# Weights cast to bf16 in DRAM ahead of use and loaded by SyncE, with four gather buffers, in a hybrid convolution and mixture-of-experts kernel

## The chip, the cores and the metric

The program runs on the 8 cores of one Trainium2 chip. Each core takes one prompt sequence of 2048 tokens and 16 decoding sequences of 4 tokens, 2112 tokens in all, and all cores read the same weights; no data goes from core to core. The metric is the device time in microseconds of the slowest core.

## The reference

One layer of a decoder trunk, with model width 1024. What is computed, cut short:

```python
mod = silu(c) @ w_ada + b_ada                  # 6 x 1024 per sequence: shift, scale, gate, twice
h = rmsnorm(x) * (1 + sc1) + sh1
b_a, c_a, h_a, v_b, g_b, mg_a, mg_b = split(h @ w_in)          # 4608 columns
y_a = (b_a * dwconv3(c_a * h_a)) @ w_out_a
y_b = silu(layernorm(dwconv31(v_b * sigmoid(g_b)) + bias)) @ w_out_b
x = x + gt1 * ((sigmoid(mg_a) * y_a + sigmoid(mg_b) * y_b) @ w_o)
h2 = rmsnorm(x) * (1 + sc2) + sh2
x = x + gt2 * moe(h2)          # top group of 4, top 2 of its 4 experts; 16 SwiGLU experts of width 256
y = rmsnorm(x)
```

The weights come as float32 in DRAM; the matmuls run in bf16.

## The kernel before

Every engine's program is written out by hand, with waits on counted marks such as `("mod", 12)` or `("y", ex, 3, 1)`. Tokens are held transposed (channels on partitions) in five passes: four of 448 tokens and a last one of 320 with the decoding tokens. Weights are in blocks of [128, 2048]: 1.05 MB in f32, 0.52 MB in bf16.

Stage one runs until about 298 us. The first modulation blocks and the projections of all passes for the long convolution come first, then the short convolution of pass 0, then the long convolution (16 groups, L494), for which `ub` is turned into `uT` through SP's DMAs (the marks `remap_in`), then the short convolutions of passes 1 to 4. Between the projections of passes 1 to 3 TensorE computes the later modulation blocks 8 to 23, one `mod(hb)` each (L388), from four buffers `ring`. The normalised result of the long convolution goes back to channel order through `zb` (`remap_out`).

Stage two, 298 to 667 us, goes over the passes: gates (`wg`), `woa`, `wob`, the merge, the output weights `wo` (L624). Beside pass i the second norm, the router and the ranks of pass i - 1 are worked out. SP stores the residual `x2s` (L1630) and the bf16 token rows `h2rows` (L1609, from two buffers `hrow`) and loads the next `xb`; GpSimd scatters the token numbers into `slotid` (L1497). `x2s` must have landed before VectorE writes over `xb` (L1139).

The expert stage, 667 to 942 us, goes over 16 experts of 416 slots. For each, GpSimd gathers the token rows by index into `xsb` (L1522, four indirect DMAs per expert, two buffers), TensorE turns them (L649), runs the hidden products with `wA` and `wB` (L661, L665) and the output with `wC` (L678), and SP stores `yslots` (L1645). Five sets of weight buffers exist. A last stage gathers the two expert rows per token, adds, normalises and stores.

All weight loads are GpSimd's, since they turn f32 into bf16: SP's queue is a hardware queue that copies, GpSimd's the software queue (q0), in which its DMAs stand in the order of issue. In the expert stage its program goes: gathers of expert ex + 2 (wait for the turned rows of ex), wait for the last output matmul of ex, three weight loads of expert ex + 5, and so on.

Of the kernel before, what the change touches and what calls it, by code (L numbers as in the profile page):

```python
# [9 lines left out]
BF16 = mybir.dt.bfloat16  # L10
# [95 lines left out]
def program(known):  # L106
# [38 lines left out]
    ys_d = nc.dram_tensor("yslots", [NE * CAP, D], BF16).ap()  # L145
    x2_d = nc.dram_tensor("x2s", [128, NDC * NT], F32).ap()
# [9 lines left out]
    with es:  # L156
# [123 lines left out]
        xsb = [al("xsb%d" % i, [TP, 4, 1024], BF16, off=aU + 8192 * i) for i in range(2)]  # L280
# [34 lines left out]
        def mod_block(hb):  # L315

            return (early[hb - 4], landed("early", hb - 4)) if 4 <= hb < 8 else (ring4[hb % 4], landed("ring", hb % 4))
# [55 lines left out]

        N2_SQ, N2_SS, N2_APPLY, N2_RT, N2_LTR, N2_ROUTE, N2_RANK, N2_SLOTS = 0, 5, 8, 17, 19, 20, 27, 28

        def tensor(pe):
# [262 lines left out]
            def ex_turn(ex):  # L640
                s = ex % 2
# [775 lines left out]
        def gpsimd(pool):  # L1417
# [6 lines left out]
            def load_mod(hb):  # L1424
                wt, there = mod_block(hb)
                if hb >= 8:
                    on.wait_ge(mm, ("mod", hb - (8 if hb < 12 else 4)))
                pool.dma_start(out=flat(wt), in_=w_ada_d[hb]).then_inc(*there.mark(hb))

# [24 lines left out]
            halo(PASSES[0])  # L1454
            on.wait_ge(mm, ("cvbs", 15))
            for hb in range(8, 12):
                load_mod(hb)
# [6 lines left out]
            for hb in range(12, 16):  # L1464
                load_mod(hb)
            halo(PASSES[1])
            for hb in range(16, 22):
                load_mod(hb)
# [3 lines left out]
            for g in range(4):  # L1472
                on.wait_ge(landed("remap_out", g), 0)
            for hb in range(22, 24):
                load_mod(hb)
            for i in range(4):
                pool.dma_start(out=flat(wo[i]), in_=w_o_d[i]).then_inc(*landed("wo", i).mark(0))
            for i in range(2):
                on.wait_ge(mm, ("mod", 20 + 2 * i))
                pool.dma_start(out=flat(woa[i]), in_=w_oa_d[i]).then_inc(*landed("woa", i).mark(0))  # L1480
                on.wait_ge(mm, ("mod", 21 + 2 * i))
                pool.dma_start(out=flat(wob[i]), in_=w_ob_d[i]).then_inc(*landed("wob", i).mark(0))
            halo(PASSES[3])

            def load_expert(ex):
                slot = ex % NWS
                done = landed("expert", slot)
                pool.dma_start(out=flat(wA[slot]), in_=w1_d[ex]).then_inc(*done.mark(ex))
                pool.dma_start(out=flat(wB[slot]), in_=w3_d[ex]).then_inc(*done.mark(ex))
                pool.dma_start(out=flat(wC[slot]), in_=w2_d[ex]).then_inc(*done.mark(ex))  # L1490
# [9 lines left out]
            for P in PASSES[1:]:  # L1500
                if P.idx == LAST:
                    on.wait_ge(mm, ("gate", 3, 1, 7))
                    for h in range(2):
                        on.wait_ge(landed("x2st", 3, h), 0)
                    load_expert(0)
                    load_expert(1)
                    on.wait_ge(mm, ("ya", 3, 7))
                    load_expert(2)
                ids_out(PASSES[P.idx - 1])
            on.wait_ge(mm, ("gate", LAST, 1, 7))  # L1510
            load_expert(3)
            load_expert(4)
# [3 lines left out]
            def load_slots(ex):  # L1516
                for r in range(2):
                    on.wait_ge(landed("rows", r), NTT - 1 - (NTT - 1 - r) % 2)
                on.wait_ge(landed("idt"), 0)
                on.wait_ge(mm, ("exT", ex - 2, 3) if ex >= 2 else ("yb", LAST, 7))  # L1520
                for t in range(4):
                    pool.indirect_dma_start(out=xsb[ex % 2][:, t, :], out_offset=None, in_=rows_d[:, :], in_offset=bass.IndirectOffsetOnAxis(ap=idt[0:TP, ex, t:t + 1], axis=0),  # L1522
                                            bounds_check=bound_t, oob_is_err=False).then_inc(*landed("slots", ex % 2).mark(ex))

            load_slots(0)
            load_slots(1)
            for ex in range(NE):
                if ex + 2 < NE:
                    load_slots(ex + 2)
                if ex + NWS < NE:  # L1530
                    on.wait_ge(mm, ("y", ex, 3, 1))
                    load_expert(ex + NWS)
# [18 lines left out]
        def sync(sp):  # L1551
# [38 lines left out]
            for rnd in range(2):  # L1590
                for g in range(4):
                    on.wait_ge(landed("remap_in", rnd, g), 0)
            for g in range(4):
# [16 lines left out]

            for g in range(4):
                on.wait_ge(landed("remap_out", g), 0)
            load_xr(PASSES[0])
            sp.dma_start(out=nbs_d[:, 0:26 * 64], in_=sb_d[:, 4 * 64:30 * 64]).then_inc(*landed("out", "nbs0").mark(0))
# [4 lines left out]
            sp.dma_start(out=nbs_d[:, 26 * 64:30 * 64], in_=nbs_t[:].rearrange("p a b c -> p (a b c)")).then_inc(*landed("out", "nbs").mark(0))  # L1619
            for P in PASSES:  # L1620
                i = P.idx
                if i:
                    rows_out(PASSES[i - 1])
                if i < LAST:
# [354 lines left out]
```

## Time and profile before

| | us |
|---|---|
| median of three runs | 1048.71 (1047.54 to 1109.14) |
| the profiled execution | 1045.57 |
| span of its slowest core (core 6) | 1043.5 |
| busy in it: TensorE, VectorE, ScalarE, GpSimd | 754.4, 456.6, 338.7, 206.4 |

| queue | MB | share of 16 DMA engines over the span |
|---|---|---|
| q0, GpSimd's | 74.29 | 40.9% |
| q1, SP's | 67.40 | 24.3% |

A busy time is the sum over an engine's instructions. The MB of a queue are counted where they are written, so a load that turns f32 into bf16 counts with half of what it reads. In a stage table the columns are: stretch and its length, busy us of TensorE's matmuls and weight loads, VectorE, ScalarE and GpSimd with numbers of instructions, granted TensorE clock as a share of full, mean share of the DMA engines, GB/s. In a timeline the columns are start, duration, engine, line, operation, out<-in and count, with the idle time before it and what ended that in brackets. A DMA's row in a timeline is its issue, not its transfer.

### The profile page before, as it was taken

What the parts mean: (1) busy time and instruction counts of PE and PEld (TensorE: products, weight loads), DVE (VectorE), ACT (ScalarE), POOL (GpSimd) and SP (SyncE); (2) the same over time, 40 slices, a digit from 0 to 9 for tenths busy, and PEclk for the clock granted to TensorE, in tenths of its full rate; (3) what the DMA queues carried; (4) which work ended last, traced back from release to release, by engine and by line L of the source; (5) the groups of instructions that cost most, each with busy time, mean ns of one, the idle gap of its engine ahead of it and who ended that gap; (6) DMA issues with size and microseconds to landing.
All of it is one profiled execution on the core that took longest, in us unless ns stands there. A gap on an engine that the chain in (4) does not pass through costs nothing.

```text
span 1043.5 us, 14536 instructions; the slowest of 8 cores (1019.9 to 1043.5 us)
## 1 busy us (share of the span) xinstructions
PE 754.4 (72%) x4975; PEld 430.8 (41%) x4982; DVE 456.6 (44%) x1029; ACT 338.7 (32%) x557; POOL 206.4 (20%) x253
## 2 busy tenths in 40 slices
PE   0488899979799999899888822486285585792652
PEld 0233454445464545354354512254153343451541
DVE  1346436463134474553645534144052333341666
ACT  1467325643122435334345151022021121221331
POOL 2300000201200002020021302542242242303730
PEclk9998999989899999999899855598697788896666
DMA  9999210599990107229038994378998997754685
GB/s 183 208 251 145 62 23 1 84 197 208 191 196 1 71 1 102 76 41 136 1 42 167 149 105 111 100 160 195 237 184 174 170 177 159 156 171 120 188 302 227
DMA packets 52977, 142.69 MB, mean 137 GB/s; under 512 B 16898, under 2 KB 27010, under 8 KB 49698
## 3 DMA queue, kind: packets, MB, share of 16 engines
q0 software_dynamic: 26752, 74.29, 40.9%
q1 hardware_dynamic: 26146, 67.40, 24.3%
q8 instruction: 43, 0.70, 0.3%
q14 instruction: 36, 0.29, 0.1%
HBM read 153.74 MB, written 36.42 MB: 182 GB/s over the span
## 4 chain that ended last, share of the span: by engine, by line
PE 41%; DMA 34%; DVE 9%; issue 6%; POOL 5%; ACT 3%; DVEq 0%; SPq 0%; another core or an unknown queue 0%; ACTq 0%; POOLq 0%
PE ps_all L409 17%; DMA xsb<-h2rows,idt 14%; DMA x2s<-xb 6%; PE ps_all L678 4%; DMA ring<-w_ada 4%; DMA early<-w_ada 3%; DMA h2rows<-hrow 3%; PE ps_all L494 3%; POOL xsb L1522 2%; PE ps_all L649 2%; DVE xb L1139 2%; PE ps_all L624 2%; PE ps_all L608 2%; PE ps_all L598 2%; PE ps_all L701 1%
## 5 line engine op out<-in xcount | busy, mean ns | idle before, releaser
L409 PE MATMUL ps_all<-hT,w1b 128*128 128x448 bf16 (+1 forms) x800 | 159.4, 360 | 15.4 <-ACT hT L736 11.4
L409 PE MATMUL ps_all<-hT,wg 128*128 128x448 bf16 (+1 forms) x640 | 127.6, 354 | 4.9 <-ACT sig L828 4.9
L649 PE MATMUL ps_all<-identB,xsb 104*128 104x104 bf16 x512 | 40.1, 247 | 108.0 <-DMA xsb<-h2rows,idt 99.4
L409 PEld LDWEIGHTS ps_all<-hT,w1b 128*128 128x128 bf16 x800 | 80.4, 102 | 86.8 <-issue 30.0
L1497 POOL DMA_INDIRECT slotid<-tok,six x38 | 36.6, 963 | 297.3 <-DVE six L1261 135.8
L917 ACT ACTIVATE yrow<-ps_all 104x512 bf16<-104x512 f32 x64 | 38.2, 597 | 160.5 <-PE ps_all L678 160.5
L409 PEld LDWEIGHTS ps_all<-hT,wg 128*128 128x128 bf16 x640 | 64.0, 102 | 59.4 <-issue 10.2
L649 PEld LDWEIGHTS ps_all<-identB,xsb 104*128 104x128 bf16 x512 | 34.4, 118 | 115.7 <-issue 113.3
L1522 POOL DMA_INDIRECT xsb<-h2rows,idt x64 | 70.3, 1099 | 42.9 <-issue 24.5
L1361 DVE COPY hE<-ps_all 128x832 bf16<-128x832 bf16 x64 | 36.3, 587 | 96.8 <-PE ps_all L649 95.2
L828 ACT ACTIVATE sig<-ps_all 128x448 bf16<-128x448 f32 (+1 forms) x80 | 40.9, 518 | 110.0 <-PE ps_all L409 98.3
L624 PE MATMUL ps_all<-merged,wo 128*128 128x448 bf16 (+1 forms) x320 | 60.5, 350 | 13.8 <-ACT hrow L856 12.2
L678 PE MATMUL ps_all<-wC,aT 128*104 128x512 bf16 x256 | 64.4, 409 | 0.8 <-DVE aT L1368 0.8
L1383 DVE CAST yrow<-ps_all 104x512 bf16<-104x512 f32 x64 | 44.2, 691 | 20.2 <-PE ps_all L678 20.2
L661 PE MATMUL ps_all<-hE,wA 128*128 128x416 bf16 x256 | 51.6, 345 | 0.9 <-DVE hE L1361 0.9
L665 PE MATMUL ps_all<-hE,wB 128*128 128x416 bf16 x256 | 51.1, 343 | 0.0
L1368 DVE TENSOR_TENSOR aT<-ps_all,slb 128x416 bf16<-128x416 f32 x32 | 18.9, 592 | 72.6 <-PE ps_all L665 72.6
L1544 POOL DMA_INDIRECT gat<-yslots,six x38 | 39.7, 1044 | 50.6 <-DMA yslots<-yrow 39.3
L624 PEld LDWEIGHTS ps_all<-merged,wo 128*128 128x128 bf16 x320 | 31.5, 100 | 41.1 <-issue 15.5
L1107 DVE TENSOR_TENSOR mtmp<-ps_all,sig 128x448 f32<-128x448 f32 (+1 forms) x40 | 23.8, 596 | 54.7 <-PE ps_all L598 49.4
L701 PE MATMUL ps_all<-dgA,gat 112*128 112x112 bf16 x224 | 22.0, 279 | 33.2 <-DMA gat<-yslots,six 27.1
L678 PEld LDWEIGHTS ps_all<-wC,aT 128*104 128x104 bf16 x256 | 34.2, 139 | 25.0 <-issue 7.4
(215 smaller groups left out, 1143.0 us busy)
## 6 DMA issues: line engine op xcount, KB each, us to landing
yslots<-yrow SPq DMA_DIRECT2D x16, 832.0 KB
ring<-w_ada POOLq DMA_DIRECT2D x20, 512.0 KB, 12.4
wA<-w POOLq DMA_DIRECT2D x16, 512.0 KB, 12.0
wB<-w POOLq DMA_DIRECT2D x16, 512.0 KB, 16.5
wC<-w POOLq DMA_DIRECT2D x16, 512.0 KB, 22.0
xs<-xT SPq DMA_DIRECT2D x4, 1792.0 KB, 13.4
xb<-xT SPq DMA_DIRECT2D x4, 1792.0 KB, 17.1
x2s<-xb SPq DMA_DIRECT2D x8, 896.0 KB, 18.9
```

The lines of the kernel that those rows point to most:

```text
L409: x = pe.matmul(PS(b, P.n), wt[:, kc, j * 128:(j + 1) * 128], hT[P.idx][:, kc, :], start=(kc == 0), stop=(kc == NDC - 1))
L624: x = pe.matmul(PS(b, P.n), wo[m // 2][:, kc, (m % 2) * 128:(m % 2 + 1) * 128], merged[:, kc, 0:P.n], start=(kc == 0), stop=(kc == NDC - 1))
L649: x = pe.transpose(pv[:, j * CAP + t * TP:j * CAP + (t + 1) * TP], xsb[s][:, t, (2 * q + j) * 128:(2 * q + j + 1) * 128], identB[0:TP, 0:TP])
L661: x = pe.matmul(PS(b1, CAP), wA[slot][:, kc, f * 128:(f + 1) * 128], hE[s][:, kc, :], start=(kc == 0), stop=(kc == NDC - 1))
L665: x = pe.matmul(PS(b3, CAP), wB[slot][:, kc, f * 128:(f + 1) * 128], hE[s][:, kc, :], start=(kc == 0), stop=(kc == NDC - 1))
L678: x = pe.matmul(ps_all[0:TP, b, :], aT_[s][:, f, t * TP:(t + 1) * TP], wC[slot][:, f, h * 512:(h + 1) * 512], start=(f == 0), stop=(f == 1))
L828: act.activation(out=dst, in_=PS(ring.bank["gate", P.idx, half, m], P.n), func=AF.Sigmoid).then_inc(*ad.mark(("gate", P.idx, half, m)))
L917: act.activation(out=yrow[ex % 2][:, t, 0:512], in_=ps_all[0:TP, ring.bank["y", ex, t, 0], :], func=AF.Copy).then_inc(*ad.mark(("y", ex, t)))
L1383: dve.tensor_copy(yrow[ex % 2][:, t, 512:1024], ps_all[0:TP, ring.bank["y", ex, t, 1], :]).then_inc(*vd.mark(("y", ex, t)))
L1497: pool.indirect_dma_start(out=idt_d[:, :], out_offset=bass.IndirectOffsetOnAxis(ap=six[k][0:rows, gt:gt + 1], axis=0), in_=tok[0:rows, gt: ...
L1522: pool.indirect_dma_start(out=xsb[ex % 2][:, t, :], out_offset=None, in_=rows_d[:, :], in_offset=bass.IndirectOffsetOnAxis(ap=idt[0:TP, ex ...
L1544: pool.indirect_dma_start(out=gat[i % 2][0:rows, ti, k, :], out_offset=None, in_=ys_d[:, :], in_offset=bass.IndirectOffsetOnAxis(ap=six[k] ...
```

## The change

Two tensors in DRAM are added: `wmix`, 24 blocks of bf16, and `wexp`, 48 blocks. GpSimd fills them with DMAs from DRAM to DRAM that turn f32 into bf16: `wmix` (modulation blocks 8 to 23, `w_o`, `w_out_a`, `w_out_b`) after `remap_in` has landed; `wexp` for experts 0 to 8 after `halo(PASSES[3])`, and for experts 9 to 11, 12 to 14 and 15 when the second gate matmul of passes 1, 2 and 3 is done. SP then loads every one of these blocks as bf16. The weights of modulation blocks 0 to 7, of the projections and of the gates are loaded as before. The gather buffers `xsb` become four, and gathers run four experts ahead.

```diff
+    wx_d = nc.dram_tensor("wexp", [3 * NE, 128, 2048], BF16).ap()
+    wm_d = nc.dram_tensor("wmix", [24, 128, 2048], BF16).ap()
...
-        xsb = [al("xsb%d" % i, [TP, 4, 1024], BF16, off=aU + 8192 * i) for i in range(2)]
+        NXS = 4
+        xsb = [al("xsb%d" % i, [TP, 4, 1024], BF16, off=o_) for i, o_ in enumerate((aU, aU + 8192, aS, aS + 8192))]
...
+        CASTS = {1: (9, 12), 2: (12, 15), 3: (15, 16)}
...
+            def cast_expert(ex):
+                for k, w_ in enumerate((w1_d, w3_d, w2_d)):
+                    pool.dma_start(out=wx_d[3 * ex + k], in_=w_[ex]).then_inc(*landed("cast", ex // 2).mark(3 * (ex % 2) + k))
...
             halo(PASSES[0])
+            for g in range(4):
+                on.wait_ge(landed("remap_in", 1, g), 0)
+            for k in range(24):
+                src = w_ada_d[8 + k] if k < 16 else w_o_d[k - 16] if k < 20 else (w_oa_d, w_ob_d)[k % 2][(k - 20) // 2]
+                pool.dma_start(out=wm_d[k], in_=src).then_inc(*landed("mix", k // 8).mark(k % 8))
             on.wait_ge(mm, ("cvbs", 15))
-            for hb in range(8, 12):
-                load_mod(hb)
             load_gate(7)
...
-            for i in range(4):
-                pool.dma_start(out=flat(wo[i]), in_=w_o_d[i]).then_inc(*landed("wo", i).mark(0))
...
             halo(PASSES[3])
+            for ex in range(0, 9):
+                cast_expert(ex)
...
             for P in PASSES[1:]:
-                if P.idx == LAST:
-                    on.wait_ge(mm, ("gate", 3, 1, 7))
-                    for h in range(2):
-                        on.wait_ge(landed("x2st", 3, h), 0)
-                    load_expert(0)
-                    load_expert(1)
-                    on.wait_ge(mm, ("ya", 3, 7))
-                    load_expert(2)
+                if P.idx < LAST:
+                    on.wait_ge(mm, ("gate", P.idx, 0, 2))
+                    for ex in range(*CASTS[P.idx]):
+                        cast_expert(ex)
                 ids_out(PASSES[P.idx - 1])
...
             for ex in range(NE):
-                if ex + 2 < NE:
-                    load_slots(ex + 2)
-                if ex + NWS < NE:
-                    on.wait_ge(mm, ("y", ex, 3, 1))
-                    load_expert(ex + NWS)
+                if ex + NXS < NE:
+                    load_slots(ex + NXS)
...
+            def load_mod(hb):
+                wt, there = mod_block(hb)
+                on.wait_ge(landed("mix", (hb - 8) // 8), 7)
+                on.wait_ge(mm, ("mod", hb - (8 if hb < 12 else 4)))
+                sp.dma_start(out=flat(wt), in_=wm_d[hb - 8]).then_inc(*there.mark(hb))
+
+            on.wait_ge(mm, ("cvbs", 15))
+            for hb in range(8, 18):
+                load_mod(hb)
...
+            for hb in range(18, 22):
+                load_mod(hb)
             for g in range(4):
                 on.wait_ge(landed("remap_out", g), 0)
             load_xr(PASSES[0])
+            on.wait_ge(landed("mix", 2), 7)
+            for i in range(4):
+                sp.dma_start(out=flat(wo[i]), in_=wm_d[16 + i]).then_inc(*landed("wo", i).mark(0))
+            for hb in range(22, 24):
+                load_mod(hb)
...
+                if i == LAST:
+                    on.wait_ge(mm, ("gate", 3, 1, 7))
+                    load_expert(0)
+                    load_expert(1)
+                    on.wait_ge(mm, ("ya", 3, 7))
+                    load_expert(2)
                 if i:
                     rows_out(PASSES[i - 1])
+                if i == LAST:
+                    on.wait_ge(mm, ("gate", LAST, 1, 7))
+                    load_expert(3)
+                    load_expert(4)
...
+                if ex + NWS < NE:
+                    on.wait_ge(mm, ("y", ex, 3, 1))
+                    load_expert(ex + NWS)
```

GpSimd's order from the first halo copy (`ua<-ua`) to that of pass 1, in the kernel before:

```order
29 L1452 COPY ua<-ua 128x4x2
30 L1428 DMA ring_93<-w_ada 128x2048
31 L1428 DMA ring_94<-w_ada 128x2048
32 L1428 DMA ring_95<-w_ada 128x2048
33 L1428 DMA ring_96<-w_ada 128x2048
34 L1431 DMA wg_137<-w_in 128x2048
35 L1431 DMA wg_135<-w_in 128x2048
```

The same place in the changed kernel, down to the expert casts:

```order
29 L1460 COPY ua<-ua 128x4x2
30 L1467 DMA wmix<-w_ada 16x16384 x16
31 L1467 DMA wmix<-w_o 16x16384 x4
32 L1467 DMA wmix<-w_out_a 16x16384
33 L1467 DMA wmix<-w_out_b 16x16384
34 L1467 DMA wmix<-w_out_a 16x16384
35 L1467 DMA wmix<-w_out_b 16x16384
36 L1439 DMA wg_137<-w_in 128x2048
37 L1439 DMA wg_135<-w_in 128x2048
38 L1439 DMA wg_132<-w_in 128x2048
...
43 L1460 COPY ua<-ua 128x4x2
44 L1436 DMA wexp<-w 16x16384 x36
```

The 24 casts stand where the first four `ring` loads stood, ahead of the gate weights `wg`; 36 expert casts (27 and 9 that are issued later, with a wait between) follow the last halo copy. A load has 128 rows, a cast 16.

SP's order at the end of stage one in the changed kernel, where before only the `zb` and `xb` transfers and the small stores stood:

```order
54 L1585 DMA ring_93<-wmix 128x2048
55 L1585 DMA ring_94<-wmix 128x2048
56 L1594 DMA zb<-zT 32x4x528 x16
57 L1585 DMA ring_95<-wmix 128x2048
58 L1585 DMA ring_96<-wmix 128x2048
59 L1585 DMA ring_93<-wmix 128x2048
60 L1585 DMA ring_94<-wmix 128x2048
61 L1601 DMA xb_147<-xT 128x3584
62 L1615 DMA wo_142<-wmix 128x2048
63 L1615 DMA wo_143<-wmix 128x2048
64 L1615 DMA wo_144<-wmix 128x2048
65 L1615 DMA wo_145<-wmix 128x2048
```

Blocks 22 and 23 follow the last row shown, and `woa` and `wob` follow them. The modulation loads have moved from GpSimd to SP, and `xb` and `wo` stand ahead of the last two.

GpSimd's order in the expert stage, first before and then changed:

```order
116 L1522 DMA xsb_188<-h2rows,idt 104x1024 x4
117 L1522 DMA xsb_189<-h2rows,idt 104x1024 x4
118 L1522 DMA xsb_188<-h2rows,idt 104x1024 x4
119 L1488 DMA wA_173<-w 128x2048
120 L1489 DMA wB_178<-w 128x2048
121 L1490 DMA wC_183<-w 128x2048
122 L1522 DMA xsb_189<-h2rows,idt 104x1024 x4
```

```order
85 L1512 DMA xsb_188<-h2rows,idt 104x1024 x4
86 L1512 DMA xsb_189<-h2rows,idt 104x1024 x4
87 L1512 DMA xsb_190<-h2rows,idt 104x1024 x4
88 L1512 DMA xsb_191<-h2rows,idt 104x1024 x4
89 L1512 DMA xsb_188<-h2rows,idt 104x1024 x4
```

Only gathers are left on GpSimd here; the three loads per expert stand on SP behind the `yslots` store.

## Rows read from the trace of the kernel before

**Rows 1.** The page of the profile, its first line.
```profile
span 1043.5 us, 14536 instructions; the slowest of 8 cores (1019.9 to 1043.5 us)
```

**Rows 2.** Stage table (columns as told above), five of its stretches.
```profile
157.00:192.00 35.00, 34.68 (x262) 17.36 (x266) 19.91 (x25) 18.01 (x28) 0.00 (x0) 1.00 0.00 1
...
348.00:410.00 62.00, 60.40 (x355) 31.68 (x353) 36.06 (x97) 29.78 (x45) 7.69 (x8) 1.00 0.25 38
410.00:478.00 68.00, 63.22 (x335) 31.68 (x333) 36.45 (x96) 28.63 (x43) 7.79 (x8) 0.95 0.40 73
...
667.00:942.00 275.00, 188.55 (x1258) 115.67 (x1256) 102.02 (x194) 53.67 (x93) 81.47 (x90) 0.83 0.82 175
```

**Rows 3.** Waits, 660 to 950 us: total us, times, longest.
```profile
PE ps_all L649 <- DMA xsb<-h2rows,idt: 99.4, 8, 23.3
```

**Rows 4.** Timeline of TensorE, the outputs of the last two experts.
```profile
920.20 3.62 PE L678 MATMUL ps_all<-wC,aT 128*104 128x512 bf16 x16
...
931.65 3.62 PE L678 MATMUL ps_all<-wC,aT 128*104 128x512 bf16 x16
```

**Rows 5.** Timeline of GpSimd in the expert stage.
```profile
719.01 0.59 POOL L1488 DMA_DIRECT2D wA<-w  x1 [15.53 <-PE ps_all L678]
...
721.01 1.13 POOL L1522 DMA_INDIRECT xsb<-h2rows,idt  x1 [0.30 <-issue]
...
725.27 1.08 POOL L1522 DMA_INDIRECT xsb<-h2rows,idt  x1 [0.30 <-issue]
```

**Rows 6.** Chain that ended last, in order of time: start, us, what.
```profile
725.27 30.63 DMA xsb<-h2rows,idt
```

**Rows 7.** DMA queues, 2 to 40 us: packets, MB, share of 16 engines.
```profile
q0 software_dynamic: 1210, 4.43, 70.5%
```

**Rows 8.** DMA queues, 667 to 942 us.
```profile
q0 software_dynamic: 9426, 29.75, 60.6%
q1 hardware_dynamic: 2187, 18.29, 21.3%
```

**Rows 9.** Timeline of SP, the last DMA of the remap.
```profile
154.52 0.60 SPq L1589 DMA_DIRECT2D uT<-ub  x1
```

**Rows 10.** DMA issues of SP: count, KB each, median us to landing.
```profile
uT<-ub SPq DMA_DIRECT2D x16, 16.0 KB, 1.8
...
nbs<-nbs_t SPq DMA_DIRECT2D x1, 128.0 KB, 11.9
...
nap<-nap_t SPq DMA_DIRECT2D x1, 4.0 KB, 8.7
```

**Rows 11.** Timeline of TensorE, the blocks it waited for.
```profile
229.78 0.58 PE L388 MATMUL ps_all<-scT,ring 128*128 128x17 bf16 x16 [6.49 <-DMA ring<-w_ada]
...
274.58 0.58 PE L388 MATMUL ps_all<-scT,ring 128*128 128x17 bf16 x16 [5.88 <-DMA ring<-w_ada]
```

**Rows 12.** The chain again, SP's stores in stage two.
```profile
394.71 4.82 DMA h2rows<-hrow
...
402.55 23.39 DMA x2s<-xb
...
467.91 26.20 DMA x2s<-xb
...
592.56 16.80 DMA h2rows<-hrow
```

**Rows 13.** Timeline of SP, the four row stores of passes 0 to 3.
```profile
393.80 7.49 SPq L1609 DMA_DIRECT2D h2rows<-hrow  x4
...
460.90 6.28 SPq L1609 DMA_DIRECT2D h2rows<-hrow  x4
...
529.46 13.07 SPq L1609 DMA_DIRECT2D h2rows<-hrow  x4
...
591.65 19.19 SPq L1609 DMA_DIRECT2D h2rows<-hrow  x4
```

**Rows 14.** DMA issues from 262 to 283 us: count, KB, us to landing.
```profile
xb<-xT SPq DMA_DIRECT2D x1, 1792.0 KB, 7.8
```

## What the change will do to the time

> **What bounds the kernel now.** I read the stage table first, then the waits of the expert stage, then its chain, then the DMA queues. The profiled core spans 1043.5 us [rows 1] and its execution took 1045.57 us, 3.1 us under the median of 1048.71, so a sum made on the trace is moved up by 3.1 at its end. The stage table [rows 2] shows one long stretch, 667 to 942 us, in which TensorE is busy for 188.55 of 275 us and the DMA engines for 0.82 of it: this is the expert stage, 16 experts in 275 us, 17.2 us each. The waits [rows 3] say what TensorE lacks: 99.4 us before the transposes of L649, for the gathered token rows `xsb`. The last two experts show the pace without that lack: the output matmuls of L678 start at 920.20 and 931.65 [rows 4], 11.45 us apart. Sixteen of these are 183 us.
>
> Why the gathers are late is in GpSimd's order [rows 5]. At 719.01 GpSimd issues three weight loads (L1488 to L1490), and then the four gathers of a later expert; the last of them, issued at 725.27, lands 30.63 us later [rows 6]. Both use the software queue. The loads wait for `("y", ex, 3, 1)`, so the gathers behind them are also issued late, and they then stand behind 3 MB of f32 weights.
>
> **The price of a transfer.** Between 2 and 40 us that queue carries almost only weight loads that read 1.05 MB of f32 and write 0.524 MB of bf16: 4.43 MB in 70.5% of 38 us [rows 7], 165 GB/s by what is written, 330 GB/s by what is read. One cast load is 0.524/165 = 3.2 us of the 16 engines. In the expert stage [rows 8] SP's queue moved 18.29 MB in 21.3% of 275 us = 58.6 us, 312 GB/s, so a bf16 load of the same tile should be 1.7 us.
>
> **Expert stage: the gain.** Engine time now: software queue 0.606 x 275 = 166.7 us, SP's 58.6, together 225 [rows 8]. The 11 later experts are 33 weight loads, 33 x 3.2 = 106 us of it. Made as bf16 loads on SP's queue they are 33 x 1.7 = 56, so the work falls to 225 - 106 + 56 = 175 us, under TensorE's 183. The gathers lose the loads ahead of them and get four buffers; GpSimd's own cost is four issues of about 1.4 us per expert (721.01 to 725.27 [rows 5]), well inside 11.45. Lower end of the stage: TensorE's busy 188 us [rows 2], a gain of 87. Upper end: now 225 us of engine time took 275, a factor of 1.22, and 175 x 1.22 = 214, a gain of 61. With both near full I take 200: a gain of **75**. Late next would be TensorE itself, then the weights on SP.
>
> **The first casts: 24 blocks during the long convolution.** GpSimd may start them when `remap_in` has landed; SP's last such DMA ends at 155.1 [rows 9], plus 1.8 to land [rows 10], 157 us. DMA is idle from 157 to 192 [rows 2]. What a cast from DRAM to DRAM costs no row shows. Below: as a cast load, 3.2 us, if reading bounds it. Above: 1.57 MB at the same 330 GB/s, 4.8 us, if reads and writes add. I take 4.0, the middle, because the written half is new traffic but need not wait for the read half. The 24 need 77, 96 or 115 us, and from 192 on they share with ten block loads (17 us) and 2.2 MB of `zb` transfers (7 us): they end at 258, 277 or 296. HBM Reference of the Trainium skill (Specifications) puts a core's share of HBM at about 358 GB/s when both cores of a pair stream; by that page a cast is estimated at 1.57/0.358 = 4.4 us and the 24 end near 286. The order shows blocks 22 and 23 behind the four `wo` loads, which wait for the last eight casts: about 12 us (five loads at 1.7, slowed by the gate weights' cast loads) after the end, so at 270, 289 or 308. TensorE now waits 6.49 and 5.88 us for blocks [rows 11] and starts the first of the last two at 274.58; without stalls it would want it at 262. Against 274.6 the casts give -4, +14 or +33: **+14**.
>
> **The expert casts: 48 in stage two.** 27 follow `halo(3)`, then 9, 9 and 3 at the second gate column of passes 1, 2 and 3. At 4 us they are 192 us, and the stage table shows DMA only 0.25 and 0.40 busy in passes 1 and 2 [rows 2], so there is room, but what SP stores there is waited for. An `h2rows` store landed in 4.82 us where the software queue was empty and in 16.80 us where six cast loads stood in it [rows 12]; tiny stores at 293 us, beside the gate loads, took 8.7 and 11.9 us, against 1.8 for the small remap DMAs [rows 10]. SP's four row stores took 7.49, 6.28 and 19.19 us [rows 13]: beside casts the first two may take 19.2 too, +12 and +13, and the third (13.07 now) +6, 31 together. The `x2s` stores are waited for 23.39 and 26.20 us in the first two of these passes [rows 12]; the index scatters that stand beside them now come behind the casts, so I take 0 to +20. In the last pass it goes the other way: nine expert loads of 1.7 us are over before the rows, so the 19.19 should fall to about 7, -12. Low end: -12. High: 31 + 20 - 12 = +39. Half of the slack in a pass may hide the row stores; I take **+20**.
>
> Three small edits cost nothing I can see. SP now waits for `("mod", ...)` ahead of the `zb` transfers, but blocks 12 and 13 are used at steps 1 and 3 of pass 2, before `zb` of group 12 is there; at 4.8 us a cast this cover thins, and the high end above includes it. SP's issues beside expert work are 33 of some 0.5 us. Buffers 2 and 3 of `xsb` wait for the last row tile, done before their turn, since buffer 0 is filled first.
>
> **Sum:** 1045.6 - 75 + 14 + 20 = 1004.6, and 3.1 for the median: **1008 us**. By the low ends 1045.6 - 87 - 4 - 12 + 3.1 = 946, by the high ones 1045.6 - 61 + 33 + 39 + 3.1 = 1060.
>
> **Rivals.**
> Clean cover (chance 0.2): casts at 3.2 us, and SP's stores unharmed. Gains 87, stage one -4, stage two -12, less a few us of friction: 945 to 980. For it: 35 us of idle DMA at 157, and 0.25 in pass 1. Against it: the 16.80 us store [rows 12].
>
 Block 8, issued at 192, lands at 224 and block 9 when the casts are over, at 253; TensorE wants it at 214, and with the 71 us of work after it stage one ends at 326 in place of 298: +28. In stage two `x2s` of pass 0, 16 rows, needs 64 us, about 44 over what pass 1 can hide, and the next three passes +25 (what is then left of the first 36 casts), +18 (half the 36 us of nine casts) and +10 (three casts, 12 us); the last pass gives 12 back: about +85. Sum: 1045.6 - 75 + 28 + 85 + 3.1 = 1087. It decides when the stretch per row passes about half a run: then the added waits equal the 75 gained. DMA: Bandwidth & Descriptors of the Trainium skill (Queues, rings and completion order) states the alternation, at packet granularity, for every queue that has work. The small stores of [rows 10] show delays of 7 to 10 us behind 8 KB rows, so some of this is real; against the full form stands the `xb` load issued at 262 us beside eight cast loads, 1.8 MB landed in 7.8 us [rows 14].
>
> The DMA engines remain the bound (0.1): moving loads between queues makes no engine faster. If the bf16 loads save only half, 25 us, and the order saves 10, the expert gain is 35 and the sum 1048.
>
> **How the numbers follow.** Forecast (0.5) 985 to 1040, clean 0.2, starved 0.2, DMA-bound 0.1. What a measurement of this kernel can tell from no change is about 2%, 21 us. Faster by more than that (under 1028): 0.44 of the forecast and 0.2 of clean, 0.64. Within it: 0.06, 0.1 and the mild edge of starved 0.03, 0.19. Slower: 0.17. The range leaves out the lowest of clean and the worst of starved: 962 to 1078; the forecast's own is 985 to 1040.
>
> **What would show it.** Expert step: the wait of L649 for `xsb` falls from 99 us to under 20 and the stage is 190 to 215 us long. First casts: blocks 22 and 23 become the last wait of stage one, around 289. Stage two: each `h2rows` landing goes to 10 us and more in passes 1 and 2, and the fourth shrinks. A landing of 30 us for a 0.5 MB block at 192 would mean the starved case; casts of 3 us or less mean the clean one. I would be wrong altogether if gathers stay late with nothing ahead of them in their queue.

## Result and profile after

The changed kernel took **1174.68 us** (median of four runs, 1167.71 to 1177.66) beside 1048.12 us for the kernel before (1040.97 to 1109.14): a ratio of 1.122 [1.1168, 1.1271], 12% slower. The forecast was 1008 us, faster; the case that it called "SP's queue starved" gave 1087. Ratios below compare only executions in which the two dies of the chip ran alike, since some executions of an eight-core program have one slower die; where a traced one had a die at a lower clock (e1, e8), the rows are those of core 6, on its other die. All times after are from the profiled execution, core 1.

The page, its first line:

```profile
span 1171.9 us, 14637 instructions; the slowest of 8 cores (1141.1 to 1171.9 us)
```

The stage table, the stretches that answer to [rows 2]:

```profile
158.00:196.00 38.00, 38.00 (x297) 18.83 (x294) 21.51 (x27) 19.22 (x30) 11.78 (x24) 1.00 1.04 125
196.00:361.00 165.00, 97.46 (x770) 55.02 (x769) 42.94 (x86) 41.08 (x90) 16.96 (x36) 0.78 0.98 183
361.00:411.00 50.00, 48.39 (x264) 25.01 (x262) 21.33 (x39) 9.88 (x17) 0.00 (x0) 1.00 1.02 114
411.00:530.00 119.00, 27.57 (x132) 12.48 (x129) 10.72 (x20) 13.41 (x20) 4.30 (x9) 0.62 0.99 131
...
835.00:1063.00 228.00, 182.44 (x1280) 110.37 (x1280) 102.76 (x198) 55.84 (x97) 60.62 (x57) 0.91 0.78 212
```

Three stages moved. Stage one ends at 361 in place of 298: **+63**. Stage two lasts 474 us (361 to 835) in place of 369: **+105**. The expert stage lasts 228 in place of 275: **-47**. The row to look at is 411 to 530, pass 1: TensorE is busy for 27.57 of 119 us, where it was busy for 63.22 of 68 [rows 2], and the DMA engines are full while they move only 131 GB/s.

What the engines waited for (us in all, times, longest), after 196, 361 and 835 us:

```profile
PE ps_all L394 <- DMA ring<-wmix: 66.2, 8, 19.1
...
DVE xb L1145 <- DMA x2s<-xb: 99.7, 2, 79.0
...
ACT hrow L862 <- DMA h2rows<-hrow: 58.5, 8, 23.5
...
PE ps_all L655 <- DMA xsb<-h2rows,idt: 28.5, 1, 28.5
...
ACT yrow L923 <- DMA yslots<-yrow: 23.9, 1, 23.9
```

The wait for gathered rows fell from 99.4 us in eight places [rows 3] to a single one of 28.5 us, at the first expert. In its place stand a wait for modulation blocks in stage one and a wait of 99.7 us for the store `x2s` in stage two.

Stage one, TensorE's largest waits (timeline) and SP's program from 195.95 on:

```profile
225.64 0.58 PE L394 MATMUL ps_all<-scT,ring 128*128 128x17 bf16 x16 [17.43 <-DMA ring<-wmix]
246.35 0.58 PE L394 MATMUL ps_all<-scT,ring 128*128 128x17 bf16 x16 [14.98 <-DMA ring<-wmix]
271.08 0.58 PE L394 MATMUL ps_all<-scT,ring 128*128 128x17 bf16 x16 [19.12 <-DMA ring<-wmix]
```

```profile
195.95 96.55 SPq L1585 DMA_DIRECT2D ring<-wmix  x10
292.58 13.98 SPq L1594 DMA_DIRECT2D zb<-zT  x16
306.66 2.11 SPq L1585 DMA_DIRECT2D ring<-wmix  x4
316.72 0.34 SPq L1601 DMA_DIRECT2D xb<-xT  x1
317.16 1.79 SPq L1615 DMA_DIRECT2D wo<-wmix  x4
319.05 5.35 SPq L1585 DMA_DIRECT2D ring<-wmix  x2
```

The first block lands with the casts still running, 29.6 us after its issue. Its row among the DMA issues of 158 to 196 us:

```profile
ring<-wmix SPq DMA_DIRECT2D x1, 512.0 KB, 29.6
```

This is the sign that the prediction had named for its starved case. Each late block makes the next `mod` mark late. SP stands for 96.55 us at ten block loads, and `zb`, which started at 210.93 before, is issued at 292.58. The chain that ended last runs through it to the last two blocks:

```profile
196.33 49.88 DMA ring<-wmix
...
305.96 10.69 DMA zb<-zT
319.05 18.54 DMA ring<-wmix
```

The start of stage two, DMA queues and issues (KB each, us to landing) of 347 to 407 us:

```profile
q0 software_dynamic: 396, 6.72, 100.0%
q1 hardware_dynamic: 464, 0.92, 4.3%
...
xb<-xT SPq DMA_DIRECT2D x1, 1792.0 KB, 119.0
x2s<-xb SPq DMA_DIRECT2D x1, 896.0 KB, 95.8
nbs<-nbs_t SPq DMA_DIRECT2D x1, 128.0 KB, 92.4
nbp<-nbp_t SPq DMA_DIRECT2D x1, 64.0 KB, 51.3
nas<-nas_t SPq DMA_DIRECT2D x1, 64.0 KB, 73.6
nap<-nap_t SPq DMA_DIRECT2D x1, 4.0 KB, 30.4
```

A 4 KB store takes 30.4 us, where it took 8.7 [rows 10], and each transfer behind it in SP's queue lands later still. `x2s` was issued at 406.75; 95.8 us later, at 502.6, VectorE goes on:

```profile
502.68 1.28 DVE L1145 SCALAR_TENSOR_TENSOR xb<-xb,gsc,rb 128x448 f32<-128x448 f32 x2 [79.04 <-DMA x2s<-xb]
```

The four row stores of SP, which answer to [rows 13]:

```profile
555.22 18.22 SPq L1606 DMA_DIRECT2D h2rows<-hrow  x4
...
622.44 31.14 SPq L1606 DMA_DIRECT2D h2rows<-hrow  x4
...
702.16 12.82 SPq L1606 DMA_DIRECT2D h2rows<-hrow  x4
...
762.72 10.30 SPq L1606 DMA_DIRECT2D h2rows<-hrow  x4
```

Together they last 72.5 us, 26.5 more than the 46.0 of before. VectorE waited 22.9 us for `x2s` in the whole of stage two before:

```profile
DVE xb L1139 <- DMA x2s<-xb: 22.9, 3, 9.1
```

Now it is 99.7, 76.8 more. Added up, the two are 103 of the 105 us of stage two.

### The profile page after: what moved, and what is told of

It is laid out like the page before. It is cut to its first block, busy times and chain, and to the rows that moved or that the text cites. A ratio compares the mean times of both kernels' runs of the same rounds, so it can differ in the third digit from the quotient of the medians.

```text
span 1171.9 us, 14637 instructions; the slowest of 8 cores (1141.1 to 1171.9 us)
## 1 busy us (share of the span) xinstructions
PE 752.4 (64%) x4982; PEld 423.2 (36%) x4982; DVE 453.0 (39%) x1029; ACT 338.7 (29%) x557; POOL 198.4 (17%) x253
## 4 chain that ended last, share of the span: by engine, by line
PE 42%; DMA 22%; another core or an unknown queue 12%; DVE 9%; issue 8%; ACT 3%; SPq 2%; POOL 2%; DVEq 0%; ACTq 0%; POOLq 0%
PE ps_all L415 15%; DMA ring<-wmix 6%; DMA h2rows<-hrow 5%; PE ps_all L684 4%; DMA yslots<-yrow 4%; PE ps_all L667 3%; DMA early<-w_ada 3%; PE ps_all L671 3%; PE ps_all L630 3%; PE ps_all L500 3%; PE ps_all L604 2%; PE ps_all L614 2%; DVE xb L1145 2%; PE ps_all L655 1%
## 5 line engine op out<-in xcount | busy, mean ns | idle before, releaser
L415 PE MATMUL ps_all<-hT,w1b 128*128 128x448 bf16 (+1 forms) x800 | 165.9, 370 | 15.2 <-ACT hT L742 11.6
L415 PE MATMUL ps_all<-hT,wg 128*128 128x448 bf16 (+1 forms) x640 | 124.1, 347 | 73.6 <-ACT sig L834 71.9
L630 PE MATMUL ps_all<-merged,wo 128*128 128x448 bf16 (+1 forms) x320 | 66.6, 366 | 32.4 <-ACT hrow L862 23.1
L394 PE MATMUL ps_all<-scT,ring 128*128 128x17 bf16 x320 | 11.3, 173 | 89.8 <-DMA ring<-wmix 66.2
L1145 DVE SCALAR_TENSOR_TENSOR xb<-xb,gsc,rb 128x448 f32<-128x448 f32 (+1 forms) x40 | 24.7, 640 | 103.3 <-DMA x2s<-xb 99.7
L655 PE MATMUL ps_all<-identB,xsb 104*128 104x104 bf16 x512 | 32.8, 216 | 46.1 <-DMA xsb<-h2rows,idt 28.5
L851 ACT ACTIVATE xb<-xb,modT_sb 128x448 f32<-128x448 f32 (+1 forms) x40 | 24.6, 631 | 116.9 <-DVE xb L1145 116.8
```

Of the source, the lines that this page charges most:

```text
L415: x = pe.matmul(PS(b, P.n), wt[:, kc, j * 128:(j + 1) * 128], hT[P.idx][:, kc, :], start=(kc == 0), stop=(kc == NDC - 1))
L630: x = pe.matmul(PS(b, P.n), wo[m // 2][:, kc, (m % 2) * 128:(m % 2 + 1) * 128], merged[:, kc, 0:P.n], start=(kc == 0), stop=(kc == NDC - 1))
L655: x = pe.transpose(pv[:, j * CAP + t * TP:j * CAP + (t + 1) * TP], xsb[s][:, t, (2 * q + j) * 128:(2 * q + j + 1) * 128], identB[0:TP, 0:TP])
L1145: dve.scalar_tensor_tensor(xh(P)[:, dc, 0:npr], xb[1 - i % 2][:, dc, 0:npr], gsc2[:, dc, 0:1], rb[:, 0:npr], ALU.mult, ALU.mult).then_inc( ...
```

## The experiments

Stage times are of each run's slowest profiled core, and of core 6 for e1 and e8. Stage one ends where SP issues `xb` of pass 1 (298.7 us before); stage two ends at TensorE's first transposes of expert rows; the expert stage ends with the last output matmuls. These ends are exact, those of the stretches above were rounded, so here the change's stages differ from before by +63, +107 and -52. Among the eight cores of before, stage one ends between 296 and 309 us, stage two lasts 346 to 367 and the expert stage 267 to 279, so a smaller difference on one core is not an effect. The runs were made on several chips; each ratio is to before on the run's own chip.

| kernel | ratio to before | stage one ends | stage two | experts |
|---|---|---|---|---|
| before | 1 | 298.7 | 367 | 279 |
| the change | 1.122 [1.1168, 1.1271] | 361.5 | 474 | 227 |
| e1: 8 KB rows | 1.0701 [1.0588, 1.0813] | 357.0 | 430 | 232 |
| e2: first casts only | 1.078 [1.0651, 1.091] | 364.8 | 381 | 285 |
| e3: expert casts only | 1.0722 [1.0592, 1.0852] | 296.7 | 492 | 235 |
| e4: gather buffers only | no difference seen | 304.2 | 366 | 278 |
| e5: e3 with one expert cast | 0.9595 [0.949, 0.97] | 304.0 | 357 | 225 |
| e6: e3 with 8 KB rows | 1.0278 [1.0136, 1.042] | 304.1 | 427 | 234 |
| e7: 8 blocks cast | see below | 292.7 | 356 | 281 |
| e8: casts in windows | 0.9508 [0.9433, 0.9583] | 295.2 | 365 | 236 |
| e9: e8 with 64 KB runs | 0.9579 [0.9503, 0.9655] | 298.9 | 370 | 251 |
| e10: 16 blocks cast | 1.0184 [1.0079, 1.0289] | 331.3 | 367 | 280 |
| e11: e8, later `x2b` | 0.9494 [0.9378, 0.961] | 297.6 | 380 | 226 |
| e12: e3 with 2 KB rows | see below | 299.8 | 442 | 233 |

Theory A: SP's queue is starved, since a cast from one contiguous tensor to another has few, long packets, and each of SP's packets waits for one. Theory B: the casts cost by their volume, wherever they stand, and the order of SP's program does the rest. They differ on a kernel that casts as much in shorter rows.

**e1, shorter rows.** The tensors in DRAM get 64 unused columns, so a cast is 128 rows of 8 KB and not 16 runs of 64 KB.

```diff
-    wx_d = nc.dram_tensor("wexp", [3 * NE, 128, 2048], BF16).ap()
-    wm_d = nc.dram_tensor("wmix", [24, 128, 2048], BF16).ap()
+    wx_d = nc.dram_tensor("wexp", [3 * NE, 128, 2112], BF16).ap()[:, :, 0:2048]
+    wm_d = nc.dram_tensor("wmix", [24, 128, 2112], BF16).ap()[:, :, 0:2048]
```

> The changed kernel in full, but both DRAM tensors get rows of 2112 elements of which 2048 are used, so that each cast is 128 rows of 8 KB in place of 16 runs of 64 KB; bytes, places and waits are the same. Theory A, long runs hold up SP's queue: the x2s wait of 79 us and the block waits of 15 to 19 us fall to about what rows of 8 KB did before, and the time falls by 100 us or more, to 1000 to 1070. Theory B, it is the traffic: 72 casts take their 4.2 to 4.7 us each whatever their rows, the waits stay, and the time stays within 20 us of 1175.

Measured 1128.96 us, between the two. Core 6, which is also the core shown for before, ends stage one at 363.9 us in the change and at 357.0 in e1, and its stage two goes from 474 to 430 us (367 before). So shorter packets gave back 43 of the 106 us that this core lost in stage two, and 7 of 65 in stage one.

The 7 us hide two changes. In the change core 6 waited 23.57, 14.19 and 18.49 us for blocks 8, 9 and 10; in e1 these waits are 7.99, 0.61 and 3.24, and from 196 to 250 us SP's queue has 29.2% of the engines' time in place of 9.0%. In their place one wait stands, for block 18:

```profile
318.25 0.58 PE L394 MATMUL ps_all<-scT,ring 128*128 128x17 bf16 x16 [39.30 <-DMA ring<-wmix]
```

```profile
251.32 48.22 SPq L1594 DMA_DIRECT2D zb<-zT  x16
```

Block 18 stands behind `zb` in SP's program and is issued at 299.64. ScalarE had finished the data of `zb` at 255.2 us, but its sixteen transfers have short rows, and their issues last 48 us beside the casts and gate loads of the other queue (951 packets of SP's, 0.90 MB, beside 950 from 272 to 300 us).

**e2 and e3, one part alone.** e2 keeps the 24 first casts and gives the experts' loads back to GpSimd; e3 keeps the experts' casts and gives the first blocks back. Both keep the four gather buffers.

```diff
-            for ex in range(0, 9):
-                cast_expert(ex)
...
+            for ex in range(NE):
+                if ex + NWS < NE:
+                    on.wait_ge(mm, ("y", ex, 3, 1))
+                    load_expert(ex + NWS)
```

> Only the first part of the change: modulation, w_o and w_out blocks cast in DRAM and loaded by SP, four gather buffers; experts' weights are loaded by GpSimd as before. Stage one ended 62 us later in the changed kernel (gates from 361 in place of 298 us). Both theories: stage one late by 60 us again, and the expert stage as before but for the gather buffers: about 1048 + 60 = 1108, less 0 to 30 for the buffers.

> Only the second part: experts' weights cast in stage two and loaded by SP, four gather buffers; modulation and output blocks as before. From the traces stage two grew from 369 to 474 us (+105) and the expert stage shrank by about 45: 1048 + 105 - 45 = 1108. If stage one's lateness had made stage two's worse, less: 1080.

e2 took 1134.28 us, 26 more than expected: stage one ends 66 us late, and `xsb` is waited for again, 98.3 us. e3 took 1128.15 us, 20 more than expected, with stage one untouched and stage two 125 us longer. Each part alone makes the kernel slower by 7 to 8%. The mean span of the eight cores is 66 us above that of before in e2, 72 in e3 and 128 in the whole change, so the two losses nearly add up, one in each stage.

**e4, the gather buffers alone.** The kernel before with four `xsb` and gathers four experts ahead.

```diff
+        NXS = 4
...
-                if ex + 2 < NE:
-                    load_slots(ex + 2)
+                if ex + NXS < NE:
+                    load_slots(ex + NXS)
```

> The kernel before with nothing but the four gather buffers, gathers issued four experts ahead, and so ahead of more weight loads in GpSimd's queue; no cast in DRAM. If the expert stage was bound by the 3.2 us of a cast load and the engines' 225 us in 275, then it shortens little: 1035 to 1048. If the place in the queue was the cause, most of the 99 us of waits goes: 225 us of engine work for the stage in place of 275, so 995 to 1015.

Measured 1056.39 beside 1051.21: no difference seen. `xsb` is waited for 83.8 us in place of 99.4. More buffers don't help gathers that stand behind f32 loads in the same queue.

**e5, the loads without the casts.** e3 with expert 0 alone cast; all experts load its three blocks, so the weights of the other fifteen are left out, while the loads keep their times and sizes.

```diff
-            for ex in range(0, 9):
-                cast_expert(ex)
+            cast_expert(0)
...
-                    sp.dma_start(out=flat(w_), in_=wx_d[3 * ex + k]).then_inc(*done.mark(ex))
+                    sp.dma_start(out=flat(w_), in_=wx_d[k]).then_inc(*done.mark(ex))
```

> The experts' part alone as in the run before, but only expert 0 is cast in DRAM (3 casts in place of 48) and all 16 experts are loaded from its three blocks, so the results of 15 experts are left out; SP's loads, the four gather buffers and every other byte stay. If the casts are what costs stage two, it goes back from 485 us (303 to 788) to about 370 and the time to 1048 - 40 = 1008. If SP's new loads or waits in stage two cost it, it stays above 1080.

Measured 1004.20 us, 4% faster than before, as expected. This is the gain without its price. Against e3 it puts the other 45 casts at 1.0722 - 0.9595 = 11% of 1048, about 118 us. One thing it changes besides: all loads read the same three blocks of DRAM. That this made them faster is not excluded by a run of its own, but the expert stage is no shorter than in the change (225 us beside 227), where every block is read once.

**e6 and e12, the experts' rows at 8 KB and 2 KB.** e3 with padded rows; e12 splits each row into four. The edits of `wexp`, e6 first and then e12:

```diff
-    wx_d = nc.dram_tensor("wexp", [3 * NE, 128, 2048], BF16).ap()
+    wx_d = nc.dram_tensor("wexp", [3 * NE, 128, 2112], BF16).ap()[:, :, 0:2048]
```

```diff
-    wx_d = nc.dram_tensor("wexp", [3 * NE, 128, 2048], BF16).ap()
+    wx_d = nc.dram_tensor("wexp", [3 * NE, 128, 4, 576], BF16).ap()[:, :, :, 0:512]
```

> The experts' part alone with casts of 128 rows of 8 KB. In the full change such rows brought stage two from 474 to 425 us. If the rows' length and the delay of stage one act apart, here too stage two falls by about 50, from 485 to 435, and the time from 1128 to 1078. If the traffic alone counts, it stays near 1128.

> The experts' part alone, casts as 512 rows of 2 KB read and 1 KB written. 64 KB runs gave 1128, 8 KB rows 1076. If SP's share of a DMA engine goes by the size of what it alternates with, shorter rows bring it down further, 1050 to 1070, unless short rows make the casts themselves slower than 4.5 us each, in which case they last longer and it stays at 1070 to 1090.

e6 took 1075.74 us, 4.4 points of ratio under e3. The queues in 303 to 403 us, for e3, e6 and e12 in this order, each with the landing of the first `x2s` stores:

```profile
q0 software_dynamic: 706, 10.48, 89.2%
q1 hardware_dynamic: 688, 3.85, 13.0%
...
x2s<-xb SPq DMA_DIRECT2D x2, 896.0 KB, 47.3
```

```profile
q0 software_dynamic: 2740, 9.97, 87.3%
q1 hardware_dynamic: 1002, 3.94, 14.3%
...
x2s<-xb SPq DMA_DIRECT2D x2, 896.0 KB, 16.9
```

```profile
q0 software_dynamic: 9556, 9.92, 92.4%
q1 hardware_dynamic: 927, 4.10, 13.3%
...
x2s<-xb SPq DMA_DIRECT2D x2, 896.0 KB, 13.2
```

With 64 KB runs the two queues take turns, 706 packets against 688. A packet of q0 holds an engine for 0.892 x 1600 / 706 = 2.0 us (16 engines, 100 us), in e6 for 0.51 us, in e12 for 0.15. The bytes cast are the same; only what SP's transfers wait for has changed. From 8 KB to 2 KB `x2s` gains 4 us, but of e12's two runs (1081.97 and 1119.09 us, beside 1065.81 for before on its chip) only the first bears comparison, and it doesn't place e12 against e6. Shorter than 8 KB is not shown to help. Even with short rows stage two stays 60 and 75 us longer than before (427 and 442 us), and VectorE still waits 64.7 and 56.7 us for `x2s`: this part goes with the casts themselves and not with their rows (e5, with three casts, has 357 us).

**e7, eight casts in the idle window.** The kernel before, with modulation blocks 8 to 15 cast from 157 to 193 us in rows of 8 KB and loaded by SP ahead of `zb`; all else stays.

```diff
+            for k in range(8):
+                pool.dma_start(out=wm_d[k], in_=w_ada_d[8 + k]).then_inc(*landed("mix", k // 4).mark(k % 4))
```

> The kernel before, with only modulation blocks 8 to 15 cast in DRAM (8 casts of 4.2 to 4.5 us, rows of 8 KB, in the idle 157 to 193 us) and loaded by SP; all else as before. If casts that end before anything is waited for cost nothing, the 6.5 us wait at 223 us goes and perhaps the later ones: 1035 to 1045. If a cast ahead of the gate weights costs its whole length, stage one is 10 to 30 us later.

It took 1041.18 and 1039.42 us beside a median of 1043.76 (1042.10 to 1054.35) for before: some 3 us less, inside the expected 1035 to 1045, but it can't be told from nothing. The block waits are 11.1 us in place of 12.4, and the first `x2s` is stored at 337.96 in place of 343.95. No cost is seen of eight casts that end before SP has work.

**e10, sixteen of them.** The same with all 16 blocks, in SP's order as changed (`zb` behind blocks 16 and 17).

```diff
+            for k in range(16):
+                pool.dma_start(out=wm_d[k], in_=w_ada_d[8 + k]).then_inc(*landed("mix", k // 4).mark(k % 4))
```

> The kernel before with all 16 later modulation blocks cast (rows of 8 KB) from 157 us on and loaded by SP; w_o, w_out_a and w_out_b stay with GpSimd. Eight such blocks gave 1041 against 1042 to 1054 before, 24 blocks gave stage one +62. 16 casts last until 157 + 16 x 4.5 = 229 us, so SP's first loads at 193 meet them and the gate weights wait behind them: half of the collision, +20 to +35, 1070 to 1080. If only the last eight (w_o and w_out, waited for ahead of blocks 22 and 23) had cost time, it stays at 1040 to 1050.

Measured 1083.65 beside 1065.81, 1.8% slower and a little above the 1070 to 1080 expected. Stage one ends 33 us later than in the trace of before, and the largest of its block waits, 14.31 us at 287.70, is that of block 18. As in e1 it stands behind `zb`, which SP issues from 247.36 to 277.48 though its data are there at 254.7.

**e8, casts only where nobody stores.** e7, four gather buffers, and casts for experts 5 to 12 only (24 blocks in place of 48, rows of 8 KB), six at a time, each group started when the last `xb` or `x2s` transfer has landed. SP loads these eight experts, GpSimd the other eight.

```diff
+            def cast_pair(j):
+                for ex in (5 + 2 * j, 6 + 2 * j):
+                    for k, w_ in enumerate((w1_d, w3_d, w2_d)):
+                        pool.dma_start(out=wx_d[3 * (ex - 5) + k], in_=w_[ex]).then_inc(*landed("cast", j).mark(3 * ((ex - 5) % 2) + k))
...
+            on.wait_ge(landed("xr", 1), 0)
+            cast_pair(0)
...
+                else:
+                    on.wait_ge(landed("x2st", P.idx - 1, 1), 0)
+                    cast_pair(P.idx)
```

> The run before this one, plus four gather buffers and casts for experts 5 to 12 only: 24 casts of 8 KB rows in four groups of six, each started when the xb load or the x2s stores just before have landed, where DMA stood idle for about 30 us in each pass; SP loads these eight experts, GpSimd the other eight. If only casts that meet SP's stores cost time, stage two stays within 15 us of 367 and the expert stage gains about 30: 1005 to 1035. If even these meet the row stores (6 x 4.5 = 27 us per group), stage two grows by 15 per pass: 1060 to 1090.

Measured 994.54 to 997.36 us, 5% faster than before, and the expectation (1005 to 1035) was too cautious. On core 6 the expert stage lasts 236 us in place of 279 and stage two 365 in place of 367. There the stores are waited for about as long as before, when it was 37.0 us for the rows and 22.9 for `x2s`:

```profile
ACT hrow L864 <- DMA h2rows<-hrow: 53.3, 9, 16.4
...
DVE xb L1147 <- DMA x2s<-xb: 10.0, 3, 5.6
```

e8 has both fewer expert casts and chosen places for them; what each of the two is worth was not tried apart.

**e9, the same with 64 KB runs.** e8 without padding.

```diff
-    wx_d = nc.dram_tensor("wexp", [24, 128, 2112], BF16).ap()[:, :, 0:2048]
+    wx_d = nc.dram_tensor("wexp", [24, 128, 2048], BF16).ap()
```

> The version with eight modulation blocks and eight experts cast in quiet stretches, with the casts as 16 runs of 64 KB in place of 128 rows of 8 KB. If long runs hurt only where SP's stores meet them, it stays within 10 us of the 997 of that version. If some groups still meet the row stores, the longer runs show it: 1005 to 1030.

It took 1019.02 us on a chip on which before takes 1065.81. The expectation was in us of e8's faster chip, so the ratios decide: 0.9579 beside e8's 0.9508, and their intervals overlap. Long packets hurt where SP's transfers meet them; kept apart, the two forms can't be told from each other.

**e11, later x2b loads.** In the expert stage the changed kernel has a new wait. The chain at expert 5:

```profile
911.23 40.51 DMA yslots<-yrow
```

A `yslots` store stands 40.51 us behind bf16 weight loads and a 1.8 MB `x2b` load in SP's queue. e11 is e8 with the three `x2b` loads behind experts 9, 11 and 13.

```diff
-                if ex == 2:
+                if ex == 9:
-                elif ex == 3:
+                elif ex == 11:
-                elif ex == 12:
+                elif ex == 13:
```

> The version with casts in quiet stretches (997), with the three x2b loads of 1.8 MB moved on SP's queue from behind experts 2, 3 and 12 to behind 9, 11 and 13. If the yslots waits of 25 us near experts 3 and 4 come from these loads standing ahead of the stores on one queue, they go, and the time falls by 10 to 25 us, to 972 to 987. If the weights alone do it, it stays at 997.

Ratio 0.9494 [0.9378, 0.961]: no difference from e8, a miss. The waits did move: over the eight cores ScalarE's wait for `yslots` is 7 to 39 us, mean 24, where e9 on the same chip has 19 to 58, mean 39, and the expert stage is 224 us in the mean, where e9 has 236. Whether the loads' place is worth some 7 us of the kernel (1011.73 against e9's 1019.02, which also has the longer runs) stays open.

## Why the prediction was wrong

**The first casts, "+14", measured +63.** The step took the casts' end as the only price. That end was nearly right: 9 casts wrote 4.72 MB in 38 us, 4.2 us each, and the 24th landed 102 us after its issue at 169.4, so they took 113 us, 4.7 each, inside the bounds of 3.2 and 4.8:

```profile
q0 software_dynamic: 272, 4.72, 103.9%
...
wmix<-w_out_b POOLq DMA_DIRECT2D x2, 512.0 KB, 102.1
```

The estimate from HBM Reference of the Trainium skill (Specifications) was 4.4 us a cast; the trace agrees to within 0.3 us. What failed is the idea that SP's block loads run beside the casts at 1.7 us each: block 8 took 29.6 us, and the next two followed it after 21 and another 25 us. TensorE waited 17.43, 14.98 and 19.12 us for these three, 51.5 of its 66.2 us of block waits, before the casts ended at 271.5.

**The "small edit" that was to cost nothing.** The prediction said of SP's wait for `("mod", ...)` ahead of `zb` that blocks 12 and 13 are used early enough. They were, by the old times; with late blocks `zb` started 82 us late, and `xb`, `wo` and the last two blocks behind it. In the changed kernel the order itself costs little, since the data of `zb` are as late as its place in the queue. The last of them is made at 297.75, where it was made at 241.32 before, as ScalarE stands at the same late blocks (72.8 us of waits for their matmuls in stage one):

```profile
297.75 0.83 ACT L783 ACTIVATE zT<-vT,cst_sb 128x528 bf16<-128x528 f32 x1 [0.77 <-DVE vT L1057]
```

The block waits behind `zb` are 4.53 and 3.81 us. Where shorter rows bring blocks 8 to 17 in time, the order does cost: 39.3 us for block 18 in e1, 14.31 in e10. So in the change the starved loads of blocks 8 to 10 bring most of the 63 us, and e1 shows that short rows alone don't win them back. e2 shows that the first casts alone bring all of the loss, and e7 that eight bring none. No run had all 24 casts with `zb` ahead of the blocks, so what the order costs in e1 is read from its trace alone.

**The expert casts, "+20", measured +105.** Of its two terms the row stores came out near in sum, in part by luck: +12, +13, +6 and -12, together +19, against +10.7, +24.9, -0.3 and -8.9, together 26.5. The other, "0 to +20" for `x2s`, was +77. This is the term that failed. It began from a misreading, too: the 23.39 and 26.20 us of [rows 12] are how long the stores were under way, and of such times VectorE waited 22.9 us in all. The forecast looked at what stands beside the store on GpSimd and not at SP's own queue while 27 casts fill q0.

**The expert stage, "-75", measured -47.** The cause of the gain was right as far as it was tried: e5 and e4 show that it comes with the bf16 loads on SP and not from the buffers alone. Whether the fewer bytes bring it or the queue that the gathers now have to themselves, and whether it needs the four buffers, no run tells apart. The last experts are 11.45 us apart, as in [rows 4]. Of the 28 us that are missing, TensorE lost 19.20 in one wait that the forecast didn't name, `yslots` behind SP's loads, and most of the other experts are 12.1 us apart and not 11.45. Even e5, without competing casts, needs 225 us where the forecast had 200. Of the last experts the timeline shows:

```profile
1025.45 3.62 PE L684 MATMUL ps_all<-wC,aT 128*104 128x512 bf16 x16
1036.90 3.62 PE L684 MATMUL ps_all<-wC,aT 128*104 128x512 bf16 x16
```

With the measured sizes the sum is 1045.6 - 47 + 63 + 105 = 1167 us; the last stage, 7 us longer, and what lies around the span give the rest to 1174.95, the profiled execution.

**The rivals.** "SP's queue starved" was the right mechanism in stage two, held at 0.2, and under-sized. It said that each of SP's rows waits for a whole run, 4 us. A packet of the casts turned out to be about half of a run (17 KB written, of 32). From 480.5, where `xb` has landed, to 529, where the second half of `x2s` is there, 16 rows took 49 us, 3 us each; the rival had 64. What it left out is what stands ahead: `nap`, `nbp`, `nas` and `nbs`, whose short rows wait one by one just as long ones do, and 1.8 MB of `xb`. They held `x2s`, issued at 406.75, until 480. So pass 1 lost 77 us and not 44. DMA: Bandwidth & Descriptors of the Trainium skill (Queues, rings and completion order) states the turns per packet; the trace agrees, in pass 1 (420 to 500 us) to one packet:

```profile
q0 software_dynamic: 478, 7.83, 86.7%
q1 hardware_dynamic: 479, 2.89, 13.2%
```

In stage one the rival named block 8 at 224 us, and TensorE had it at 225.64; but it put the end there at +28. It had the casts end at 253, and they ended 18 us later, and it counted no wait after them, where TensorE waited 14.7 us more for blocks. Its turning point, a stretch per row of about half a run, does not follow from its own prices either: half of 28 + 85 is 56 us, and not yet the 75 gained. Against this rival the prediction weighed an `xb` load that landed in 7.8 us beside eight cast loads [rows 14]. That row was the wrong witness: those loads have 128 rows of 8 KB, and their packets are short, as in e6 (1210 packets for 4.43 MB in [rows 7]).

"Clean cover" and "the DMA engines remain the bound" did not happen: in the expert stage the DMA engines were 0.78 busy, and it was 47 us shorter.

## What to carry to other kernels

A transfer between DRAM tensors that "uses idle DMA time" must be priced by what its packets do to the other queue, not by its bytes alone: while one runs, count every transfer in the queue of the stores, in order, small ones with many rows too. Start such casts on the landing of the last store that someone waits for, in groups that end before the next, and cast no more than fits there: with 32 casts so placed in place of 72 at will, +12% became -5% here (e8). Before a load is put into a queue that copies in order, list what stands ahead of it and behind it, and when its own wait will be met if everything before is late.

## What was not expected of the hardware

A contiguous copy that turns f32 into bf16 moved about 17 KB written per packet (6.72 MB in 396 packets), and beside it a queue whose packets held 2 KB in the mean (0.92 MB in 464) got 4.3% of the engines' time against 100.0% for the other. The turns are of one packet each (479 against 478 from 420 to 500 us). Breaking the destination's contiguity by 128 bytes a row cut a packet's time from 2.0 to 0.51 us and the landing of a 0.9 MB store from 47.3 to 16.9 us, at the same bytes. Such short packets still hold back a transfer whose own rows are shorter: sixteen `zb` transfers of about 1 KB rows took 48 us to issue beside them (e1).
